# A LayerNorm's base work on GpSimd: started earlier, in whole rows, and with the scaling of its vectors moved from ScalarE

## The chip, the cores and the metric

One core of a Trainium2 chip runs the whole program. The metric is device time in microseconds; the kernel before took 2127.02 us as the median of three runs (2119.79 to 2127.37). Names of the engines: PE is TensorE, DVE is VectorE, ACT is ScalarE, POOL is GpSimd, SP only issues DMAs.

## What is computed

A backbone of two layers with a residual stream that is normalised after each sub-layer (post-norm). There are 512 latent tokens and 256 context tokens of 1024 features in float32. Layer 0 is a gated MLP over chunks, layer 1 a two-way retention of four heads; a squared-ReLU MLP follows each.

```python
for i in range(DEPTH):
    ...
    x = _layernorm(DN_ALPHA * x + g1 * y_l, ln1_g[i], ln1_b[i])
    x = _layernorm(DN_ALPHA * x + g2 * _sq_relu_mlp(x * (1.0 + s2) + sh2, ffn_w1[i], ffn_w2[i]),
                   ln2_g[i], ln2_b[i])
    if need_ctx_out:
        ctx = _layernorm(DN_ALPHA * ctx + g1c * y_c, ln1_g[i], ln1_b[i])
        ctx = _layernorm(DN_ALPHA * ctx + g2c * _sq_relu_mlp(ctx * (1.0 + s2c) + sh2c, ffn_w1[i], ffn_w2[i]),
                         ln2_g[i], ln2_b[i])
```

With xn for the normalised row, the next sub-layer needs two things from a LayerNorm: its input h, in which gain, shift and modulation are folded into a scale and a shift for each feature, and the base of the next sum, alpha * (xn * gain + shift).

## The kernel before

The tokens lie in tiles of 128: `res_lat` has four tiles (1024 features in each partition), `res_ctx` two more in layer 0. Every matrix product is made of three matmuls of values split in two parts, hi and lo (`mm3`, L554 to L558). Weights come by DMA in units of 128x1024; ACT copies the hi part (`split_hi`, L857), DVE subtracts it to get the lo part (`split_lo`, L1127), and PE waits for the lo part (`lo_done`). There are two slots for split units, so a unit is split while PE works on the one before it.

The phases are listed in PHASES: gmlp, ln0a, ffn0, ln0b, heads, ln1a, ffn1, ln1b. In a phase that produces a sum, DVE multiplies each finished PSUM bank by the gate (`drain`, L1234, two `gy` buffers), and POOL adds the result to the residual tile (`add_one`, L1607, one half row of 512 at a time).

The three LayerNorm phases in between, ln0a, ln0b and ln1a, go like this. In the last piece POOL adds the second halves and takes the power -0.5 of each variance (`power`, L1597). ACT (L897), and for the last tiles DVE (L1193), normalise the tiles in place. PE transposes them against an identity (L703), in two groups of tiles: for 768 tokens the latent tiles and then the context tiles, in ln1a tiles 0 and 1 and then 2 and 3 (`LN_GROUPS`). A group has eight steps, one for each 128 features; `ln0.7` and `ln1.7` are the last steps of the two groups. From each PSUM bank ACT makes the hi part of the transposed input hT (L912, L916, L920) and DVE the lo part in `ln_split`: L1216 from PSUM, L1220 `TENSOR_TENSOR` from two tiles in SBUF, L1223 `TENSOR_SCALAR`. The first products of the next phase wait for hT_lo one block of 128 features at a time (`fresh`, L571): in ffn0 the first half of the tokens (up0.0) needs group 0 only and the second half (up0.1) group 1; in the heads phase q0 needs group 0; in ffn1 the first unit needs both groups.

The base of the next sum is made by POOL. The gain and shift vectors lie in `lnbc`, broadcast to all partitions; ACT multiplies them by alpha once (`scale_lnbc`, L887, ahead of the LayerNorm). POOL's `ln` (L1637) waits for that and for all 16 hT_lo blocks of the phase, then does a mul and an add for each half row. In ln0a it has six tiles, in ln0b and ln1a four. Its count `res_base` lets POOL go on with the next sums, SP load the next lnbc and, in the heads, ACT go on.

Each engine carries out its instructions in the order in which they are written; waits are on semaphores.

Of the kernel before, what the change touches and what calls it, by code (L numbers as in the profile page):

```python
# [27 lines left out]
ACT = mybir.ActivationFunctionType  # L28
# [129 lines left out]
def before(kind, phase, i=0):  # L158

    return i * PER[phase][kind] + BASE[phase][kind]  # L160
# [51 lines left out]
def build(nc, w_units, mod0_units, mod1_units, xT_d, x_d, ctx_d, cols_d, cvec_d, wsT_d, bs_d, bv_d, ln_d, decay_d, dist_d, rope_d,  # L212
          small_d, out_d):
    keep = ExitStack()
    with keep:
# [150 lines left out]
        def res(t):  # L366
            return res_lat[:, t, :] if t < LAT else res_ctx[:, t - LAT, :]
# [480 lines left out]
        def _(act):  # L848
# [37 lines left out]

            def scale_lnbc(k, lnbc):  # L887

                act.wait_ge(lnbc_in, 32 * (k + 1))
                nc.scalar.activation(lnbc[:, :, :], lnbc[:, :, :], ACT.Copy, scale=ALPHA).then_inc(lnbc_scaled, 1)  # L890

            def ln(phase, tiles, n_gates, next_phase, split_after=1):
# [89 lines left out]
            for p in range(PIECES_A):  # L982
# [14 lines left out]
                down_splits("gmlp", p, CH)  # L997
            scale_lnbc(0, lnbc0)
            ln("ln0a", TILES0, 4, "ffn0")
# [26 lines left out]
            ffn("ffn0", PIECES_F - 1, 2, HALF0, act_hi0)  # L1026
            scale_lnbc(1, lnbc0)
            ln("ln0b", TILES0, 2, "heads", 0)
# [74 lines left out]
            head(HEADS - 1)  # L1103
            scale_lnbc(2, lnbc1)
            ln("ln1a", LAT, 2, "ffn1")
# [482 lines left out]
        def _(pool):  # L1588
# [20 lines left out]
            def add(phase, i, tiles):  # L1609
                for half in range(2):  # L1610
                    for t in range(tiles):
                        add_one(phase, i, half, t, tiles)
# [19 lines left out]
            def diagonals(phase, layer, part, n):  # L1632
                pool.wait_ge(stage_lo, before("stage", phase))
                for j in range(n):
                    diagonal(layer, part, j)

            def ln(phase, k, lnbc, tiles):  # L1637

                pool.wait_ge(lnbc_scaled, k + 1)
                pool.wait_ge(stage_lo, before("stage", phase) + 2 * KC)  # L1640
                for t in range(tiles):
                    for h in range(2):
                        c = slice(h * 512, (h + 1) * 512)
                        gt(res(t)[:, c], res(t)[:, c], lnbc[:, 0, c], ALU.mult).then_inc(res_mul, 1)
                        pool.wait_ge(res_mul, 2 * (BASE_RES[phase] - TILES0 + t) + h + 1)
                        last = gt(res(t)[:, c], res(t)[:, c], lnbc[:, 1, c], ALU.add)
                    last.then_inc(res_base, 1)

# [17 lines left out]
            for p in range(PIECES_A - 1):  # L1666
                add("gmlp", p, TILES0)
            add_last("gmlp", PIECES_A - 1, TILES0, "ln0a", lambda: diagonals("ln0a", 0, 5, 4))
            ln("ln0a", 0, lnbc0, TILES0)
            pool.wait_ge(res_base, BASE_RES["ln0b"])  # L1670
            with nc.gpsimd.Fori(0, PIECES_F - 1) as p:
                add("ffn0", p, TILES0)
            add_last("ffn0", PIECES_F - 1, TILES0, "ln0b", lambda: diagonals("ln0b", 1, 2, 2))
            ln("ln0b", 1, lnbc0, LAT)
            pool.wait_ge(res_base, BASE_RES["ln1a"])
# [11 lines left out]
            add_last("heads", HEADS - 1, LAT, "ln1a", lambda: diagonals("ln1a", 1, 5, 2))  # L1687
            ln("ln1a", 2, lnbc1, LAT)
            pool.wait_ge(res_base, BASE_RES["ln1b"])
# [6 lines left out]
            gt(res(0), res(0), lnbc1[:, 0, :], ALU.mult).then_inc(res_mul, 1)  # L1696
            pool.wait_ge(res_mul, 2 * (BASE_RES["ln1b"] - TILES0) + 1)
            gt(res(0), res(0), lnbc1[:, 1, :], ALU.add).then_inc(res_base, 1)
# [84 lines left out]
```

## Time and profile before

| | |
|---|---|
| time of the profiled execution | 2127.02 us |
| its span | 2125.2 us |
| granted TensorE clock, mean | 0.989 |
| PE busy (matmuls) | 2063.8 us, 97% |
| DVE busy | 1049.8 us, 49% |
| ACT busy | 599.2 us, 28% |
| POOL busy | 497.7 us, 23% |

Busy times are of the span from the first to the last instruction. The shares are means over stages that differ much: PE is busy nearly everywhere, and the other engines matter where PE waits for them. In the timelines each line has the start, the length, the engine, the line of the kernel, output and inputs with their shapes, and in brackets the idle time before it and what ended that. A row with xN has N instructions run together and their total length. Where two rows of one engine seem to overlap by some 0.1 us, the second had begun while the first ended.

### The profile page before, as it was taken

How to read it: one execution, taken by the hardware profiler on the slowest of the kernel's cores; microseconds unless marked ns; L12 is line 12 of the kernel's file. 1: busy time of each engine (PE TensorE's matmuls, PEld its weight loads, DVE VectorE, ACT ScalarE, POOL GpSimd, SP SyncE). 2: the span in 40 equal slices, each digit the busy share in tenths (PEclk: the TensorE clock that was granted, in tenths of full speed). 3: DMA queues.
4: the chain of work that ended last, by engine and by line, in shares of the span. 5: the costliest groups of instructions: out<-in, count | busy, mean ns of one | idle time of the engine just before them, and what ended most of it. 6: DMA issues, size and time to landing. Idle time of an engine off the chain costs nothing.

```text
span 2125.2 us, 27839 instructions
## 1 busy us (share of the span) xinstructions
PE 2063.8 (97%) x9932; PEld 1719.1 (81%) x9932; DVE 1049.8 (49%) x1527; ACT 599.2 (28%) x856; POOL 497.7 (23%) x381
## 2 busy tenths in 40 slices
PE   6999999999999999999999999999999989999996
PEld 3778899888888888888878878878878867888884
DVE  3335544459443344344483644544543576445446
ACT  2223122225112222221253223223313342332221
POOL 0300302337430232023350020020020037223323
PEclk9999999999999999999999999999999999999998
DMA  9741111123223322333122121121221212222321
GB/s 371 268 162 66 60 60 60 60 99 109 91 87 118 118 81 96 118 118 111 57 75 70 50 91 65 60 85 60 70 75 60 70 60 89 99 97 91 118 90 58
DMA packets 58045, 204.32 MB, mean 96 GB/s; under 512 B 6640, under 2 KB 7024, under 8 KB 57840
## 3 DMA queue, kind: packets, MB, share of 16 engines
q1 hardware_dynamic: 57104, 199.96, 26.9%
q10 hardware_dynamic: 864, 3.28, 0.4%
q8 instruction: 55, 0.90, 0.2%
q14 instruction: 22, 0.18, 0.0%
HBM read 201.12 MB, written 2.10 MB: 96 GB/s over the span
## 4 chain that ended last, share of the span: by engine, by line
PE 93%; issue 2%; DVE 2%; POOL 2%; DMA 1%; ACT 0%; SPq 0%; DVEq 0%; POOLq 0%; ACTq 0%
PE bank L556 30%; PE bank L558 29%; PE bank L557 29%; PE bank L666 2%; PE bank L752 1%; POOL res_lat L1607 1%; DMA mod<-mod_units_d 1%; DVE w_lo L1127 1%; POOL rstd L1597 0%; PE bank L809 0%; PE bank L703 0%; ACT w_hi L857 0%; PE bank L676 0%; DVE res_lat L1289 0%; DVE bst L1179 0%
## 5 line engine op out<-in xcount | busy, mean ns | idle before, releaser
L1127 DVE TENSOR_TENSOR w_lo<-raw,w_hi 128x1024 fp32r<-128x1024 f32 x256 | 349.9, 1367 | 453.0 <-ACT w_hi L857 452.2
L857 ACT ACTIVATE w_hi<-raw 128x1024 fp32r<-128x1024 f32 x256 | 270.3, 1056 | 759.4 <-PE bank L558 758.7
L1607 POOL TENSOR_TENSOR res_lat<-res_lat,gy 128x512 f32<-128x512 f32 x192 | 264.3, 1405 | 891.9 <-DVE gy L1234 882.3
L556 PE MATMUL bank<-hT_hi,w_hi 128*128 128x384 f32 (+2 forms) x1216 | 432.4, 356 | 13.5 <-DVE w_lo L1127 9.1
L558 PE MATMUL bank<-hT_hi,w_lo 128*128 128x384 f32 (+2 forms) x1216 | 427.3, 351 | 0.0
L557 PE MATMUL bank<-hT_lo,w_hi 128*128 128x384 f32 (+2 forms) x1216 | 427.2, 351 | 0.0
L556 PEld LDWEIGHTS bank<-hT_hi,w_hi 128*128 128x128 f32 x1216 | 230.4, 189 | 47.0 <-issue 14.8
L556 PE MATMUL bank<-w_hi,hT_hi 128*128 128x512 f32 x640 | 252.4, 394 | 4.6 <-DVE hT_lo L1136 4.6
L557 PE MATMUL bank<-w_lo,hT_hi 128*128 128x512 f32 x640 | 250.1, 391 | 0.0
L558 PE MATMUL bank<-w_hi,hT_lo 128*128 128x512 f32 x640 | 250.0, 391 | 0.0
L557 PEld LDWEIGHTS bank<-hT_lo,w_hi 128*128 128x128 f32 x1216 | 230.5, 190 | 16.3 <-issue 0.2
L558 PEld LDWEIGHTS bank<-hT_hi,w_lo 128*128 128x128 f32 x1216 | 230.3, 189 | 15.9
L556 PE MATMUL bank<-w_hi,act_hi 128*128 128x512 f32 x576 | 228.4, 396 | 0.0
L558 PE MATMUL bank<-w_hi,act_lo 128*128 128x512 f32 x576 | 227.4, 395 | 0.0
L557 PE MATMUL bank<-w_lo,act_hi 128*128 128x512 f32 x576 | 227.3, 395 | 0.0
L1234 DVE TENSOR_TENSOR gy<-bank,gate_lat 128x512 f32<-128x512 f32 x192 | 131.1, 690 | 102.2 <-POOL res_lat L1607 60.8
L1444 DVE TENSOR_TENSOR stage<-rbuf 128x384 f32<-128x384 f32 (+1 forms) x96 | 67.0, 699 | 225.5 <-ACT rbuf L1013 225.5
L1597 POOL TENSOR_TENSOR rstd<-veps,mhalf 128x1 f32<-128x1 f32 x58 | 34.6, 597 | 522.5 <-DVE veps L1188 522.5
L556 PEld LDWEIGHTS bank<-w_hi,hT_hi 128*128 128x128 f32 x640 | 120.6, 188 | 40.9 <-issue 15.3
L556 PE MATMUL bank<-w_hi,pa_hi 128*128 128x512 f32 x384 | 153.1, 399 | 0.5 <-issue 0.2
L557 PE MATMUL bank<-w_lo,pa_hi 128*128 128x512 f32 x384 | 151.6, 395 | 0.0
L558 PE MATMUL bank<-w_hi,pa_lo 128*128 128x512 f32 x384 | 151.6, 395 | 0.0
(150 smaller groups left out, 2414.8 us busy)
## 6 DMA issues: line engine op xcount, KB each, us to landing
raw<-w_units_d SPq DMA_DIRECT2D x256, 512.0 KB, 3.3
mod<-mod_units_d SPq DMA_DIRECT2D x48, 512.0 KB, 8.3
mod<-mod_units_d SPq DMA_DIRECT2D x64, 384.0 KB, 3.9
lnbc<-ln_d SPq DMA_DIRECT2D x8, 512.0 KB, 5.6
xT<-xT_d SPq DMA_DIRECT2D x4, 768.0 KB, 13.2
dec<-dist_d ACTq DMA_DIRECT2D x4, 768.0 KB, 4.3
res_lat<-x_d SPq DMA_DIRECT2D x1, 2048.0 KB, 14.6
out_d<-res_lat SPq DMA_DIRECT2D x4, 512.0 KB, 3.2
```

The source lines that it names most:

```text
L556: nc.tensor.matmul(out, s_hi, m_hi, start=first, stop=False)
L557: nc.tensor.matmul(out, s_hi, m_lo, start=False, stop=False)
L558: return nc.tensor.matmul(out, s_lo, m_hi, start=False, stop=last)
L666: last = nc.tensor.matmul(bank[rows][tile:tile + 32, 0:w], scT[:, n, :], buf[:, s, block * w:(block + 1) * w], start=n < 2, stop=n >= KC - ...
L752: last = nc.tensor.matmul(bank[4 + h][:, j * P:(j + 1) * P], vtok[:, 3 * h + j, col], wsT[:, g, :], start=True, stop=True)
L857: nc.scalar.activation(w_hi[:, slot(phase, k), :], raw[:, s, :], ACT.Copy).then_inc(hi_done, 1)
L1127: tt(w_lo[:, w, :], raw[:, s, :], f32(w_hi[:, w, :]), ALU.subtract).then_inc(lo_done, 1)
L1234: tt(gy[:, e % 2, :], bank[t][:, :], gate_of(t)[:, half * 512:(half + 1) * 512], ALU.mult)\
L1444: tt(st, r, r, ALU.mult).then_inc(stage_full, 1)
L1597: gt(rstd[:, s:s + 1], veps[:, s:s + 1], mhalf[:, s:s + 1], ALU.pow).then_inc(rstd_ready, 1)
L1607: gt(r, r, gy[:, e % 2, :], ALU.add).then_inc(res_added, 1)
```

## The change

Three edits. `scale_lnbc` goes from ACT to POOL: it is now a `tensor_scalar` over the 128x2048 elements of lnbc, issued ahead of the last piece's adds in ln0a and ln0b and behind them in ln1a. POOL's `ln` waits for each tile's group on PE's last transpose of it instead of the last hT_lo. And it works on whole rows of 1024 instead of halves.

```diff
-            def scale_lnbc(k, lnbc):
-                act.wait_ge(lnbc_in, 32 * (k + 1))
-                nc.scalar.activation(lnbc[:, :, :], lnbc[:, :, :], ACT.Copy, scale=ALPHA).then_inc(lnbc_scaled, 1)
...
-            scale_lnbc(0, lnbc0)
             ln("ln0a", TILES0, 4, "ffn0")
...
-            def ln(phase, k, lnbc, tiles):
+            def scale_lnbc(k, lnbc):
+
+                pool.wait_ge(lnbc_in, 32 * (k + 1))
+                nc.gpsimd.tensor_scalar(lnbc[:, :, :], lnbc[:, :, :], ALPHA, None, ALU.mult)\
+                    .then_inc(lnbc_scaled, 1)
+
+            def ln(phase, k, lnbc, tiles, all_tiles):
 
                 pool.wait_ge(lnbc_scaled, k + 1)
-                pool.wait_ge(stage_lo, before("stage", phase) + 2 * KC)
                 for t in range(tiles):
-                    for h in range(2):
-                        c = slice(h * 512, (h + 1) * 512)
-                        gt(res(t)[:, c], res(t)[:, c], lnbc[:, 0, c], ALU.mult).then_inc(res_mul, 1)
-                        pool.wait_ge(res_mul, 2 * (BASE_RES[phase] - TILES0 + t) + h + 1)
-                        last = gt(res(t)[:, c], res(t)[:, c], lnbc[:, 1, c], ALU.add)
-                    last.then_inc(res_base, 1)
+                    g = [t < t1 for _, t1 in LN_GROUPS[all_tiles]].index(True)
+                    pool.wait_ge(pe_step, step_of(phase, 0, f"ln{g}.{KC - 1}"))
+                    gt(res(t), res(t), lnbc[:, 0, :], ALU.mult).then_inc(res_mul, 1)
+                    pool.wait_ge(res_mul, BASE_RES[phase] - TILES0 + t + 1)
+                    gt(res(t), res(t), lnbc[:, 1, :], ALU.add).then_inc(res_base, 1)
...
             for p in range(PIECES_A - 1):
                 add("gmlp", p, TILES0)
+            scale_lnbc(0, lnbc0)
             add_last("gmlp", PIECES_A - 1, TILES0, "ln0a", lambda: diagonals("ln0a", 0, 5, 4))
...
             add_last("heads", HEADS - 1, LAT, "ln1a", lambda: diagonals("ln1a", 1, 5, 2))
-            ln("ln1a", 2, lnbc1, LAT)
+            scale_lnbc(2, lnbc1)
+            ln("ln1a", 2, lnbc1, LAT, LAT)
```

On POOL's queue at the border of gmlp's third and fourth pieces, ahead of ln0a (`gy` is the gated sum, `modc` the modulation columns), before:

```order
L1607 TENSOR_TENSOR res_ctx<-res_ctx,gy 128x512 x2
L1607 TENSOR_TENSOR res_lat<-res_lat,gy 128x512 x4
L1607 TENSOR_TENSOR res_ctx<-res_ctx,gy 128x512 x2
L1629 TENSOR_TENSOR stage<-ident,modc 128x512 x2
L1629 TENSOR_TENSOR rbuf<-ident,modc 128x512 x2
```

The same place in the changed kernel, where L1599 and L1621 are the old L1607 and L1629:

```order
L1599 TENSOR_TENSOR res_ctx<-res_ctx,gy 128x512 x2
L1632 TENSOR_SCALAR lnbc<-lnbc 128x2048
L1599 TENSOR_TENSOR res_lat<-res_lat,gy 128x512 x4
L1599 TENSOR_TENSOR res_ctx<-res_ctx,gy 128x512 x2
L1621 TENSOR_TENSOR stage<-ident,modc 128x512 x2
L1621 TENSOR_TENSOR rbuf<-ident,modc 128x512 x2
```

The scaling now stands between two pieces of adds. On the same queue at ln1a, before:

```order
L1597 TENSOR_TENSOR rstd<-veps,mhalf 128x1
L1607 TENSOR_TENSOR res_lat<-res_lat,gy 128x512
L1597 TENSOR_TENSOR rstd<-veps,mhalf 128x1 x2
L1644 TENSOR_TENSOR res_lat<-res_lat,lnbc 128x512
L1646 TENSOR_TENSOR res_lat<-res_lat,lnbc 128x512
```

And at ln1a in the changed kernel:

```order
L1589 TENSOR_TENSOR rstd<-veps,mhalf 128x1
L1599 TENSOR_TENSOR res_lat<-res_lat,gy 128x512
L1589 TENSOR_TENSOR rstd<-veps,mhalf 128x1 x2
L1632 TENSOR_SCALAR lnbc<-lnbc 128x2048
L1641 TENSOR_TENSOR res_lat<-res_lat,lnbc 128x1024
L1643 TENSOR_TENSOR res_lat<-res_lat,lnbc 128x1024
```

Here the scaling stands behind the last power and ahead of the base work, whose rows are twice as wide and half as many. The instructions of DVE and PE and their order are the same in both kernels.

## Rows read from the trace of the kernel before

**Rows 1.** Timeline of PE at ln0a: start us, us long, engine, line, operation, count [idle before].

```profile
488.67 0.66 PE L703 MATMUL bank<-ident,res_lat 128*128 128x128 f32 x4 [0.56 <-DVE rbuf L1216]
...
490.83 0.42 PE L556 MATMUL bank<-hT_hi,w_hi 128*128 128x384 f32 x1
...
499.33 0.85 PE L666 MATMUL bank<-mod,scT 128*32 128x384 f32 x8
```

**Rows 2.** Timeline of DVE at ln0a.

```profile
490.19 0.68 DVE L1220 TENSOR_TENSOR hT_lo<-stage,hT_hi 128x512 fp32r<-128x512 f32 x1
490.79 0.48 DVE L1223 TENSOR_SCALAR hT_lo<-rbuf,colB 128x512 fp32r<-128x512 f32 x1
...
493.34 0.41 DVE L1220 TENSOR_TENSOR hT_lo<-stage,hT_hi 128x256 fp32r<-128x256 f32 x1
...
497.11 0.35 DVE L1223 TENSOR_SCALAR hT_lo<-rbuf,colB 128x256 fp32r<-128x256 f32 x1
```

**Rows 3.** Waits: engine and line waited for: us in total, times, longest.

```profile
POOL res_lat L1644 <- DVE hT_lo L1223: 38.5, 3, 14.1
```

**Rows 4.** Timelines of POOL and DVE behind ln0a.

```profile
498.96 2.14 POOL L1646 TENSOR_TENSOR res_lat<-res_lat,lnbc 128x512 f32<-128x512 f32 x1
...
497.62 2.35 DVE L1127 TENSOR_TENSOR w_lo<-raw,w_hi 128x1024 fp32r<-128x1024 f32 x1 [0.16 <-ACT w_hi L857]
499.89 3.19 DVE L1444 TENSOR_TENSOR stage<-rbuf 128x384 f32<-128x384 f32 x2
```

**Rows 5.** Timelines of POOL and DVE at the end of the program.

```profile
2114.09 3.20 POOL L1698 TENSOR_TENSOR res_lat<-res_lat,lnbc 128x1024 f32<-128x1024 f32 x1
...
2106.62 1.47 DVE L1193 TENSOR_SCALAR res_lat<-res_lat,mv,rstd 128x1024 f32<-128x1024 f32 x1
...
2111.74 3.36 DVE L1294 SCALAR_TENSOR_TENSOR res_lat<-res_lat,rstd,lnbc 128x1024 f32<-128x1024 f32 x1
```

**Rows 6.** Timelines of ScalarE, SP and POOL ahead of ln0a, and the page on the load.

```profile
471.18 1.90 ACT L890 ACTIVATE lnbc<-lnbc 128x2048 f32<-128x2048 f32 x1
...
445.43 0.43 SPq L448 DMA_DIRECT2D lnbc<-ln_d  x1
...
lnbc<-ln_d SPq DMA_DIRECT2D x8, 512.0 KB, 5.6
...
459.08 5.05 POOL L1607 TENSOR_TENSOR res_lat<-res_lat,gy 128x512 f32<-128x512 f32 x4 [50.47 <-DVE gy L1234]
```

**Rows 7.** Timelines of POOL and DVE in the first v pieces.

```profile
96.97 5.50 POOL L1654 TENSOR_SCALAR res_ctx<-res_ctx 128x1024 f32<-128x1024 f32 x2
...
90.41 1.22 DVE L1127 TENSOR_TENSOR w_lo<-raw,w_hi 128x1024 fp32r<-128x1024 f32 x1 [4.59 <-ACT w_hi L857]
99.80 2.03 DVE L1127 TENSOR_TENSOR w_lo<-raw,w_hi 128x1024 fp32r<-128x1024 f32 x1 [8.16 <-ACT w_hi L857]
```

**Rows 8.** Timelines of DVE and PE at ln1a.

```profile
1741.32 0.81 DVE L1193 TENSOR_SCALAR res_lat<-res_lat,mv,rstd 128x1024 f32<-128x1024 f32 x1 [0.44 <-POOL rstd L1597]
1742.05 1.22 DVE L1127 TENSOR_TENSOR w_lo<-raw,w_hi 128x1024 fp32r<-128x1024 f32 x1
...
1748.54 0.56 PE L556 MATMUL bank<-hT_hi,w_hi 128*128 128x512 f32 x1 [4.38 <-DVE hT_lo L1220]
...
1761.77 0.50 PE L556 MATMUL bank<-hT_hi,w_hi 128*128 128x512 f32 x1 [0.51 <-DVE w_lo L1127]
```

**Rows 9.** Timelines of PE and DVE at ln0b.

```profile
1072.65 0.89 PE L703 MATMUL bank<-ident,res_lat 128*128 128x128 f32 x4 [0.56 <-DVE rbuf L1216]
...
1076.47 0.48 PE L556 MATMUL bank<-hT_hi,w_hi 128*128 128x512 f32 x1
...
1081.86 0.35 DVE L1223 TENSOR_SCALAR hT_lo<-rbuf,colB 128x256 fp32r<-128x256 f32 x1
...
1084.85 1.25 DVE L1127 TENSOR_TENSOR w_lo<-raw,w_hi 128x1024 fp32r<-128x1024 f32 x1 [2.56 <-ACT w_hi L857]
```

**Rows 10.** Busy time by stretch at ln1a: us, each engine (count), granted clock, DMA, GB/s.

```profile
1748.00:1752.00 4.00, 3.46 (x9) 2.75 (x10) 3.60 (x12) 4.00 (x10) 0.00 (x0) 0.60 0.01 2
```

More of the change, by code:

```diff
@@ L1026, in _ @@
             ffn("ffn0", PIECES_F - 1, 2, HALF0, act_hi0)
-            scale_lnbc(1, lnbc0)
             ln("ln0b", TILES0, 2, "heads", 0)
@@ L1103, in _ @@
             head(HEADS - 1)
-            scale_lnbc(2, lnbc1)
             ln("ln1a", LAT, 2, "ffn1")
@@ L1667, in _ @@
                 add("gmlp", p, TILES0)
+            scale_lnbc(0, lnbc0)
             add_last("gmlp", PIECES_A - 1, TILES0, "ln0a", lambda: diagonals("ln0a", 0, 5, 4))
-            ln("ln0a", 0, lnbc0, TILES0)
+            ln("ln0a", 0, lnbc0, TILES0, TILES0)
             pool.wait_ge(res_base, BASE_RES["ln0b"])
@@ L1672, in _ @@
                 add("ffn0", p, TILES0)
+            scale_lnbc(1, lnbc0)
             add_last("ffn0", PIECES_F - 1, TILES0, "ln0b", lambda: diagonals("ln0b", 1, 2, 2))
-            ln("ln0b", 1, lnbc0, LAT)
+            ln("ln0b", 1, lnbc0, LAT, TILES0)
             pool.wait_ge(res_base, BASE_RES["ln1a"])
@@ L1696, in _ @@
             gt(res(0), res(0), lnbc1[:, 0, :], ALU.mult).then_inc(res_mul, 1)
-            pool.wait_ge(res_mul, 2 * (BASE_RES["ln1b"] - TILES0) + 1)
+            pool.wait_ge(res_mul, BASE_RES["ln1b"] - TILES0 + 1)
             gt(res(0), res(0), lnbc1[:, 1, :], ALU.add).then_inc(res_base, 1)
```

## Prediction

> **What bounds the kernel now.** I read the page first. TensorE (PE) is busy for nearly all of the span, so a wait costs time only where PE itself stands still, and the chain of waits shows where: at the three changes of phase with a LayerNorm (ln0a at 470 to 498 us, ln0b at 1055 to 1083, ln1a at 1731 to 1753). I then read the timeline of those stretches engine by engine. At ln0a the transposes of group 0 are over at 489.33 (488.67 + 0.66), the first matmul of ffn0 starts at 490.83, and both up-projections of its first unit are through at 499.33, when the small modulation matmuls begin [rows 1]. In that stretch PE lives from hand to mouth on hT_lo, and its maker is DVE: per pair of feature blocks one STT from PSUM, one TENSOR_TENSOR stage minus hT_hi and one TENSOR_SCALAR, the last of them ending at 497.46 [rows 2]. PE's matmuls need them block by block. So in each LayerNorm DVE's `ln_split` is what the end hangs on. POOL is idle there: its base work (L1644, L1646) waits for the last hT_lo and starts just behind it; that is the wait of 38.5 us in three pieces [rows 3].
>
> **What happens when POOL and DVE run together.** The timeline right behind 497.6 shows it. DVE's w_lo (1024 columns, 1.22 us alone in rows 7) took 2.35, ending at 499.97; POOL's add, recorded from 498.96, ended at 501.10, 1.13 after DVE was done; DVE's next two L1444 (384 columns) took 3.19 together [rows 4]. Each op ends a fixed time behind one of the other engine: they take turns, one instruction each. The same is to be seen with 1024 columns at the very end: DVE's L1294, recorded from 2111.74, took 3.36 and ended at 2115.10, and POOL's add, recorded from 2114.09, ended at 2117.29, 2.19 behind it [rows 5]. So a POOL tensor_tensor shuts DVE out for 1.13 us at 512 columns and 2.19 at 1024. DVE's TENSOR_SCALAR queues too: one of 1024 columns took 1.47 beside POOL's adds [rows 5] and 0.81 with POOL idle [rows 8]. DVE instructions with a PSUM operand (gy, the STT of `ln_split`) keep their length beside POOL, so an STT runs under a POOL op.
>
> **The change, part by part.**
> Scaling of lnbc. ScalarE loses three ACTIVATEs of 1.90 us [rows 6], behind each of which it waited for nbias anyway, so it gains nothing. POOL gains three TENSOR_SCALARs of 2048 columns: about 5.5 us each, twice the 2.75 of 1024 columns [rows 7]. At ln0a it is queued ahead of the twelve adds of the last piece. The load's second half is issued at 445.43, such loads land in 5.6 us, so the scaling runs from about 451 to 457, and the first add starts at 459.08 [rows 6]: hidden, by 2 us; an overrun would hold back gy and with it the down banks. At ln0b the load was issued a piece earlier and it runs in an idle POOL. At ln1a it stands behind the last rstd, from 1741.3 to 1746.8, beside the w_lo of 1742.05 [rows 8] and the first pairs of `ln_split`. How long this form shuts DVE out is read from the two DVE ops that met it: POOL's six ran back to back, the last two in 5.50 us from 96.97, one each 2.75. So the last started at 99.72, and the w_lo of 99.80 took 2.03, 0.81 more than its own; three earlier, one started at about 88.6, and the w_lo of 90.41, some 1.8 us into it, took just 1.22 [rows 7]. So about 0.9 us of 2.75; for 2048 columns I take 1.9, that is 1.1 us more for the w_lo of 1742.05. The bounds are 0 and the whole instruction, 4.6.
> The Trainium skill ("SBUF — State Buffer", section "Who interferes with whom") says that the pair of ports which VectorE and GpSimd share is an exclusive lock held for the whole instruction, and that a DVE instruction with two SBUF inputs meets it. The tensor_tensor rows agree (2.19 of an op of 1024 columns); the w_lo of 1.22 us in rows 7, begun in the middle of a POOL TENSOR_SCALAR, does not. By the rule ln1a would cost 3.5 us more than I sum below.
>
> The base work: halves joined. 24 muls and 24 adds of 512 columns (and 4 and 4 of the context) become 14 and 14 of 1024. POOL's total hardly changes (2 x 1.13 against 2.19), and POOL's own end is waited for by nobody nearby. But DVE now gets one instruction in per 2.2 us instead of per 1.13.
> The base work: the earlier start. It now waits for PE's last transpose of the tile's group, not for the last hT_lo. This puts all of it beside `ln_split`.
>
> *ln0a.* POOL starts at about 489.5 with 12 ops. DVE then has, in this order, four queueing ops of group 0 (0.6 and 0.4 us for the tt and the ts, their durations in rows 2 less the 0.08 by which such records overlap) and eight of group 1 (0.33 and 0.27). Exactly one POOL op gets ahead of each of the twelve: a pair costs 2 x 2.2 + 1.0 = 5.4 us in group 0 and 2 x 2.2 + 0.6 = 5.0 in group 1, the STTs hidden. 489.5 + 2 x 5.4 + 4 x 5.0 = 520.3 for the last hT_lo, which was there at 497.46. PE's last three matmuls follow (0.53 a block, from 48 matmuls in 8.5 us of rows 1): 521 against 499.33, so 21.7 us. The w_lo of the next unit is ready at 521.4, behind the modulation matmuls: free.
> *ln0b.* 8 ops from 1073.5, since group 0's transposes end at 1073.54 [rows 9]. Four of them go into group 0's last two pairs: 1073.5 + 2 x 5.4 = 1084.3. The fifth delays w_lo (1084.3 + 2.2 + 1.1 = 1087.6), the last three group 1, which then needs 4 pairs x 1.0 + 3 x 2.2, less 0.8 of hidden STTs: 1097.4 for the last hT_lo, against 1082.2 [rows 9]. Behind it come ScalarE's table load and split and DVE's w_lo, which ended at 1086.10 (1084.85 + 1.25) and now ends 15.2 later, at 1101.3. PE wants that unit after its first two, 48 matmuls of 0.23 from 1076.47, at 1087.5 [rows 9]: 1.4 us of slack. So 13.8 us.
> *ln1a.* 8 ops, from 1746.8 (behind the scaling). By then DVE is at its third pair (1.1 us late). One op delays the ts of that pair, to 1749.5; six go into three further pairs, 15.0, to 1764.5; the eighth and the last two pairs take 2.2 + 0.6 + 1.0: 1768.3. PE's first up unit ends one block later at about 1769.2 and the next can start at 1769.5 with its w_lo. Before, its 24 matmuls ran from 1748.54: nine by about 1752.3 [rows 10], the other 15 at 0.23 each (39 of them in the 9.0 us to 1761.26, where the second unit ends) to 1755.7 [rows 8]. That is 13.8 us. The wait of 0.51 behind the second unit [rows 8] goes.
> *The clock.* At ln1a PE stood idle for 4.4 us, the granted clock fell to 0.60 as the mean of the next 4 us, between the levels of 2.4 and 1.2 GHz [rows 10], and nine matmuls cost 3.7 in place of 2.1 (9 x 0.23): 1.6 us. At each of the three stages PE will now run with gaps for 10 to 30 us, so I add this once each, 5; at ln1a the old loss is hidden in DVE's pace and comes again one unit later.
> What goes: DVE no longer has POOL beside it in the first up units (497 to 538 and after). PE had hardly a wait there, so it is worth 0.5 us.
>
> Sum: 21.7 + 13.8 + 13.8 + 5 - 0.5 = 54 us. The profiled execution took 2127.02 us with a span of 2125.2, and it is itself the median of the runs shown. Forecast 2127 + 54 = 2181 us, 2.5% slower.
>
> **The rivals.**
> A. Only DVE's ops with two SBUF inputs queue, not the short TENSOR_SCALARs (0.35 and 0.48 us). For: the one that was seen to queue had 1024 columns. Then one POOL op per pair goes into `ln_split`: at ln0a seven by the w_lo that ends at 508.8 instead of 499.97 (8.6 us for PE), and the other five fall on the first up unit, whose five queueing ops then need 5 x 2.2 + 3.2 = 14 us where PE takes 10: 4 more. ln0b 11, ln1a 13, clock 5, in all 42: 2168.
> B. A joined op lets DVE in half way, as POOL's TENSOR_SCALAR does in rows 7. Holds of 1.1 halve 28 x 2.2 = 62 us of shutting out by 31; slack takes the rest: about 2152. Against: 2.19 in rows 5.
> C. It does not slow down. The place is DVE between 489.5 and 497.5: if a DVE op found there goes ahead of POOL's next one whenever both are ready, DVE keeps its pace and POOL fills the gaps, ends sooner, and takes its load off the up units. Then the time is 2126. It is decided by who gets the turn when DVE has several ops in a row; if DVE's extra wait per op is under 0.1 us, it holds. Against: in rows 4, DVE had two L1444 in a row, and their 3.19 us is two turns of about 0.45 and two POOL ops of 1.13.
> The Trainium skill says in the same section that issue order decides who blocks; with both always ready, that is taking turns, as rows 4 show.
>
> **How the numbers follow.** Forecast 0.65, A 0.15, B 0.12, C 0.08. The likeliest one's own range is 2165 to 2198: down if the start of POOL slips by an op or two per stage (2.2 each), up by the 3.5 us of the scaling and by slower clocks, some 10. Taking in A and B, the range is 2148 to 2198. This kernel's change can be told from none at about 0.5%, 10.6 us. Forecast, A and B lie all above it, C within; a gain of over 10 us has no place to come from, since PE's waits that the change could remove are under 1 us: 0.02 for it, 0.06 for the same, 0.92 for slower.
>
> **What would show it.** Right: in the profile of after, hT_lo's TENSOR_TENSOR and TENSOR_SCALAR at 2.4 to 2.8 us each between 490 and 520, alternating one to one with POOL ops of about 2.6 to 2.8; PE's rows waiting for hT_lo; the first modulation matmuls of ffn0 near 521; lower granted clock there; w_lo at its 1.22 us beyond. For A: the TENSOR_SCALARs keep 0.35 to 0.48 us. For B: about 1.6 us. Wrong: DVE's rows in `ln_split` unchanged, or POOL's first base op not starting until 497.

## The result: 2.7% slower, and the profile after

| | before | after |
|---|---|---|
| median of the runs shown side by side | 2124.76 us (2119.79 to 2127.37) | 2180.68 us (2176.01 to 2188.23) |
| ratio, with its 95% interval | | 1.0269 (1.023 to 1.0309) |
| profiled execution, its span | 2127.02, 2125.2 us | 2179.7, 2177.8 us |
| granted TensorE clock, mean | 0.989 | 0.978 |
| PE busy | 2063.8 us | 2075.6 us |

The forecast was 2181 us. That it meets the median of 2180.68 so closely is in part luck: it stood on 2127.02 us for the kernel before, 2.3 more than the median beside which the change ran, and on a cost of 54 us where the two medians lie 55.9 apart. The page of the profile of after has the new wait in its groups and in its list of waits. Columns of a group: line, engine, operation, operands, count | busy us, mean ns | idle before, and what ended most of it.

```profile
PE 89%; issue 4%; DVE 4%; POOL 2%; DMA 1%; ACT 0%; SPq 0%; DVEq 0%; ACTq 0%; POOLq 0%
...
L556 PE MATMUL bank<-hT_hi,w_hi 128*128 128x384 f32 (+2 forms) x1216 | 436.1, 359 | 51.5 <-DVE hT_lo L1212 26.4
...
L1119 DVE TENSOR_TENSOR w_lo<-raw,w_hi 128x1024 fp32r<-128x1024 f32 x256 | 339.9, 1328 | 458.2 <-ACT w_hi L857 457.3
```

```profile
ACT stage L907 <- DVE hT_lo L1212: 47.5, 11, 10.1
```

Ahead of these matmuls PE now stands idle for 51.5 us in all, where it was 13.5 on the page of before, and 26.4 of them end with L1212, which is `ln_split`'s subtraction (L1220 of before). ScalarE waits 47.5 us for it. Line numbers of DVE are 8 lower than before; POOL's L1644 and L1646 are now L1641 and L1643, and the scaling is L1632.

To see where the 52.6 us between the two spans came from, I cut both traces at the same five instructions: the start of the gate's matmuls (L689, "the gate" below) ahead of ln0a, ln0b and ln1a, the start of PE's first L809 in the first head, and POOL's last block of adds. Before has them at 478.32, 1062.33, 1736.05, 1208.93 and 2101.39 us, after at 477.56, 1084.23, 1769.94, 1246.28 and 2153.94.

| stretch | before | after | difference | predicted |
|---|---|---|---|---|
| ln0a and ffn0 | 584.01 | 606.67 | +22.7 | 21.7 + 1.7 - 0.5 |
| ln0b, to the first head | 146.60 | 162.05 | +15.4 | 13.8 + 1.7 |
| heads | 527.12 | 523.66 | -3.5 | 0 |
| ln1a and ffn1 | 365.34 | 384.00 | +18.7 | 13.8 + 1.6 |
| before the first and behind the last | 502.13 | 501.42 | -0.7 | 0 |

Two rows are as predicted. Two are not: ln1a is 3.3 us dearer, and the heads, which the change does not touch, are 3.5 cheaper in this pair of traces, which hides it in the 52.6. The medians are 55.9 apart, near the 56.1 that the two traces give without that gain.

*ln0a.* Timelines of DVE and POOL in the changed kernel: start, length, then as in [rows 2].

```profile
499.48 0.47 DVE L1208 SCALAR_TENSOR_TENSOR rbuf<-bank,colS,hT_hi 128x256 f32<-128x256 f32 x1
499.87 2.18 DVE L1212 TENSOR_TENSOR hT_lo<-stage,hT_hi 128x256 fp32r<-128x256 f32 x1
501.98 2.44 DVE L1215 TENSOR_SCALAR hT_lo<-rbuf,colB 128x256 fp32r<-128x256 f32 x1
...
499.24 2.53 POOL L1641 TENSOR_TENSOR res_lat<-res_lat,lnbc 128x1024 f32<-128x1024 f32 x1
501.85 2.42 POOL L1643 TENSOR_TENSOR res_lat<-res_lat,lnbc 128x1024 f32<-128x1024 f32 x1
504.23 2.40 POOL L1641 TENSOR_TENSOR res_lat<-res_lat,lnbc 128x1024 f32<-128x1024 f32 x1
```

The two DVE instructions took 0.41 and 0.35 in [rows 2]; now each ends just behind a POOL instruction. The SCALAR_TENSOR_TENSOR, which reads PSUM, keeps its 0.47. A pair of blocks takes 4.86 us (the next one starts at 504.34). The last hT_lo ended at 519.00 (516.56 + 2.44). PE on the same stretch, and the windows (busy us and count of each engine, granted clock, DMA):

```profile
516.69 0.69 PE L556 MATMUL bank<-hT_hi,w_hi 128*128 128x384 f32 x1 [1.17 <-DVE hT_lo L1212]
...
519.06 0.69 PE L556 MATMUL bank<-hT_hi,w_hi 128*128 128x384 f32 x1 [1.04 <-DVE hT_lo L1215]
...
520.32 2.52 PE L666 MATMUL bank<-mod,scT 128*32 128x384 f32 x12
...
510.00:520.00 10.00, 5.59 (x15) 3.44 (x13) 10.00 (x6) 0.49 (x1) 8.70 (x4) 0.50 0.00 0
520.00:524.00 4.00, 4.00 (x21) 1.81 (x20) 3.07 (x6) 2.37 (x4) 0.00 (x0) 0.69 0.58 154
524.00:528.00 4.00, 4.00 (x25) 4.00 (x24) 0.59 (x2) 0.49 (x1) 0.00 (x0) 1.00 0.99 368
```

PE waits about a microsecond for every block. With such gaps the granted clock is 0.50, the lower level of 1.2 GHz, and it is back at 2.4 GHz from 524. While PE waits for DVE that costs next to nothing; what counts is what PE loses in the 4 us behind 520, at 0.69.

*ln1a.* POOL, DVE and PE of the changed kernel:

```profile
1775.16 5.37 POOL L1632 TENSOR_SCALAR lnbc<-lnbc 128x2048 f32<-128x2048 f32 x1
1780.61 2.67 POOL L1641 TENSOR_TENSOR res_lat<-res_lat,lnbc 128x1024 f32<-128x1024 f32 x1
...
1775.21 5.86 DVE L1185 TENSOR_SCALAR res_lat<-res_lat,mv,rstd 128x1024 f32<-128x1024 f32 x1 [0.44 <-POOL rstd L1589]
1780.99 3.37 DVE L1119 TENSOR_TENSOR w_lo<-raw,w_hi 128x1024 fp32r<-128x1024 f32 x1
...
1781.12 3.67 PE L703 MATMUL bank<-ident,res_lat 128*128 128x128 f32 x16 [5.68 <-DVE res_lat L1185]
1802.68 0.77 PE L556 MATMUL bank<-hT_hi,w_hi 128*128 128x512 f32 x1 [17.89 <-DVE hT_lo L1212]
...
1809.49 0.39 PE L558 MATMUL bank<-hT_hi,w_lo 128*128 128x512 f32 x1
```

Here is the part that I had not seen. The scaling and the normalising of the last tile (L1193 in [rows 8], 0.81 us) are released by the same event, the last rstd. POOL was first by 0.05 us, and the normalising took 5.86: the whole of the scaling and its own length. PE's transposes of group 1 wait for it. Then w_lo stands behind the first product of the base work. The row of 1809.49 is the last matmul of the first unit.

### The profile page after: what moved, and what is told of

Read it like the earlier page. It is cut to its first block, busy times and chain, and to the rows that moved or that the text cites. A ratio compares the mean times of both kernels' runs of the same rounds, so it can differ in the third digit from the quotient of the medians.

```text
span 2177.8 us, 27811 instructions
## 1 busy us (share of the span) xinstructions
PE 2075.6 (95%) x9932; PEld 1724.4 (79%) x9932; DVE 1075.8 (49%) x1527; ACT 594.8 (27%) x853; POOL 493.2 (23%) x356
## 3 DMA queue, kind: packets, MB, share of 16 engines
q1 hardware_dynamic: 57104, 199.96, 26.4%
## 4 chain that ended last, share of the span: by engine, by line
PE 89%; issue 4%; DVE 4%; POOL 2%; DMA 1%; ACT 0%; SPq 0%; DVEq 0%; ACTq 0%; POOLq 0%
PE bank L556 29%; PE bank L558 28%; PE bank L557 28%; PE bank L666 2%; DVE hT_lo L1215 2%; PE bank L752 1%; POOL res_lat L1599 1%; DVE w_lo L1119 1%; DMA mod<-mod_units_d 1%; DVE rbuf L1208 0%; POOL rstd L1589 0%; PE bank L809 0%; ACT w_hi L857 0%; PE bank L676 0%; DVE res_lat L1281 0%
## 5 line engine op out<-in xcount | busy, mean ns | idle before, releaser
L1119 DVE TENSOR_TENSOR w_lo<-raw,w_hi 128x1024 fp32r<-128x1024 f32 x256 | 339.9, 1328 | 458.2 <-ACT w_hi L857 457.3
L556 PE MATMUL bank<-hT_hi,w_hi 128*128 128x384 f32 (+2 forms) x1216 | 436.1, 359 | 51.5 <-DVE hT_lo L1212 26.4
L1599 POOL TENSOR_TENSOR res_lat<-res_lat,gy 128x512 f32<-128x512 f32 x192 | 264.4, 1406 | 910.8 <-DVE gy L1226 901.2
L1436 DVE TENSOR_TENSOR stage<-rbuf 128x384 f32<-128x384 f32 (+1 forms) x96 | 57.8, 603 | 241.6 <-ACT rbuf L1007 241.6
## 6 DMA issues: line engine op xcount, KB each, us to landing
xT<-xT_d SPq DMA_DIRECT2D x4, 768.0 KB, 13.6
res_lat<-x_d SPq DMA_DIRECT2D x1, 2048.0 KB, 13.8
```

The lines of the kernel that those rows point to most:

```text
L556: nc.tensor.matmul(out, s_hi, m_hi, start=first, stop=False)
L1119: tt(w_lo[:, w, :], raw[:, s, :], f32(w_hi[:, w, :]), ALU.subtract).then_inc(lo_done, 1)
L1436: tt(st, r, r, ALU.mult).then_inc(stage_full, 1)
L1599: gt(r, r, gy[:, e % 2, :], ALU.add).then_inc(res_added, 1)
```

## Experiments

Each was timed in turn with the kernel before on the same chip: the first four on one chip beside 2125.41 us (13 runs), the last four on another beside 2121.7 us (18 runs). Ratios are against that neighbour. Differences by stretch come from the cuts named above, in one profiled execution of each against the one trace of before (2127.02 us). They do not add up to the difference of the medians: that trace is 5.3 us above the neighbour of the last four, and the trace with memsets (2134.8 us) is the slowest of its ten.

| kernel | median us | ratio (95%) | ln0a | ln0b | heads | ln1a |
|---|---|---|---|---|---|---|
| early start, halves | 2154.8 | 1.0135 (1.0117 to 1.0153) | +9.4 | +12.2 | -0.9 | +9.5 |
| whole rows, late start | 2145.3 | 1.0096 (1.0079 to 1.0113) | +10.7 | +2.7 | -2.4 | +6.4 |
| scaling on POOL alone | 2128.73 | 1.0015 (1.0001 to 1.0029) | +1.6 | -0.6 | -1.1 | +6.3 |
| after, scaling on ScalarE | 2178.8 | 1.0252 (1.0232 to 1.0272) | +22.8 | +15.5 | -0.7 | +14.7 |
| early start, quarters | 2131.57 | 1.0051 (1.0034 to 1.0067) | +1.7 | +3.3 | -6.6 | +1.5 |
| after without the base work | 2129.06 | 1.0029 (1.0018 to 1.004) | -0.1 | -0.9 | -2.2 | +4.6 |
| after, scaling later at ln1a | 2177.05 | 1.0261 (1.0244 to 1.0278) | +22.7 | +15.4 | -6.8 | +18.4 |
| after, memsets as base work | 2127.3 | 1.0023 (1.0011 to 1.0035) | +1.6 | +1.1 | +0.5 | +4.9 |

**The parts of the change, one at a time.** The early start alone, to the kernel before:

```diff
-                pool.wait_ge(stage_lo, before("stage", phase) + 2 * KC)
                 for t in range(tiles):
+                    g = [t < t1 for _, t1 in LN_GROUPS[all_tiles]].index(True)
+                    pool.wait_ge(pe_step, step_of(phase, 0, f"ln{g}.{KC - 1}"))
                     for h in range(2):
```

> The kernel before with one part of the change: the base work starts behind PE's last transpose of the group, still in halves of 512 columns, scaling on ScalarE. Theory 1 (POOL and DVE take turns, one instruction each, so the early start puts POOL's holds of 1.13 us into ln_split): at ln0a twelve holds, the last hT_lo some 10 us later than before, ln0b 10, ln1a 13, clock 3: about +35 us over before. Rival W (the doubled width is what costs, the earlier start is harmless): within 10 us of before.

Measured: 29.4 us more, 5.6 under the number that I had set; ln1a took +9.5 where 13 stood. It is far outside rival W's 10. Timeline of DVE in this kernel at ln0a:

```profile
497.88 0.47 DVE L1216 SCALAR_TENSOR_TENSOR rbuf<-bank,colS,hT_hi 128x256 f32<-128x256 f32 x1
498.28 1.10 DVE L1220 TENSOR_TENSOR hT_lo<-stage,hT_hi 128x256 fp32r<-128x256 f32 x1
499.30 1.36 DVE L1223 TENSOR_SCALAR hT_lo<-rbuf,colB 128x256 fp32r<-128x256 f32 x1
```

Each of the two stands behind one POOL instruction of 512 columns; the pair costs 1.10 - 0.41 + 1.36 - 0.35 = 1.70 us more, against 3.86 with whole rows (2.18 - 0.41 + 2.44 - 0.35).

Whole rows with the late start:

```diff
-                    for h in range(2):
-                        c = slice(h * 512, (h + 1) * 512)
-                        gt(res(t)[:, c], res(t)[:, c], lnbc[:, 0, c], ALU.mult).then_inc(res_mul, 1)
...
+                    gt(res(t), res(t), lnbc[:, 0, :], ALU.mult).then_inc(res_mul, 1)
```

> The kernel before with one part of the change: base ops of 1024 columns, but started behind the last hT_lo as before, scaling on ScalarE. Theory 1: ln_split is untouched; DVE's ops in the first up units are each held 2.19 instead of 1.13 us, five to a unit at ln0a (14 us of DVE against 10 of PE) and three at ln1a (9 against 5.5): DVE falls behind PE in the first two or three units, +8 to +18 us over before. Rival W: most of the 55 us. Rival N (these waits are all hidden): 0 to +2.

Measured: 19.9 us more, a little above what I had expected. DVE and PE behind ln0a in this kernel:

```profile
496.71 3.44 DVE L1127 TENSOR_TENSOR w_lo<-raw,w_hi 128x1024 fp32r<-128x1024 f32 x1 [0.18 <-ACT w_hi L857]
500.08 5.41 DVE L1444 TENSOR_TENSOR stage<-rbuf 128x384 f32<-128x384 f32 x2
505.41 5.42 DVE L1136 TENSOR_TENSOR act_lo<-stage,act_hi 128x384 fp32r<-128x384 f32 x2
...
514.24 0.44 PE L556 MATMUL bank<-hT_hi,w_hi 128*128 128x384 f32 x1 [2.74 <-DVE w_lo L1127]
...
528.18 0.44 PE L556 MATMUL bank<-hT_hi,w_hi 128*128 128x384 f32 x1 [3.00 <-DVE w_lo L1127]
```

With halves the two L1444 took 3.19 [rows 4] and PE did not notice; at 5.41 DVE can no longer keep up with the first up units, and PE waits twice for w_lo, 5.7 us. The other 5.0 of the stretch's 10.7 are mostly the granted clock, some 4 by my estimate: it was 0.92 from 490 to 500, 0.66 from 515 to 520 and 0.74 from 530 to 535, where before had 1.00 (0.08 x 10 + 0.34 x 5 + 0.26 x 5 = 3.8). So the late base work was hidden only because it was cut small. The two costs of the base work nearly add up: 29.4 + 19.9 = 49.3 against the whole without the scaling, 2178.8 - 2125.4 = 53.4.

The scaling alone, moved to POOL in the kernel before, at the same three places as in the change:

```diff
-            def scale_lnbc(k, lnbc):
-                act.wait_ge(lnbc_in, 32 * (k + 1))
-                nc.scalar.activation(lnbc[:, :, :], lnbc[:, :, :], ACT.Copy, scale=ALPHA).then_inc(lnbc_scaled, 1)
...
+                nc.gpsimd.tensor_scalar(lnbc[:, :, :], lnbc[:, :, :], ALPHA, None, ALU.mult)\
+                    .then_inc(lnbc_scaled, 1)
```

> The kernel before with one part of the change: the scaling of lnbc on POOL, base work late and in halves. Reading of the trace after: at ln1a DVE's TENSOR_SCALAR of the last tile starts 0.05 us behind POOL's scaling and is held for all 5.4 us of it, +5 us and a clock loss of up to 2: +5 to +8 us over before. The step as predicted (0.9 us of 2.75 held): +1 us.

Measured: 3.3 us more (0.2 to 6.2 by the interval), under the 5 to 8 that I had expected for the whole and over the +1 of the step as predicted, but not clear of either; the stretch of ln1a of its profiled execution, +6.3, lies in the 5 to 8. The +1.6 at ln0a is the clock and not the scaling: it was 0.90 and 0.87 from 480 to 490 and 490 to 495, long after the scaling, where before had 1.00. POOL and DVE at ln0a and at ln1a:

```profile
451.06 5.38 POOL L1632 TENSOR_SCALAR lnbc<-lnbc 128x2048 f32<-128x2048 f32 x1 [43.68 <-DMA lnbc<-ln_d]
...
453.35 2.44 DVE L1119 TENSOR_TENSOR w_lo<-raw,w_hi 128x1024 fp32r<-128x1024 f32 x1 [5.00 <-ACT w_hi L857]
...
1739.84 5.37 POOL L1632 TENSOR_SCALAR lnbc<-lnbc 128x2048 f32<-128x2048 f32 x1
...
1739.90 5.86 DVE L1185 TENSOR_SCALAR res_lat<-res_lat,mv,rstd 128x1024 f32<-128x1024 f32 x1 [0.44 <-POOL rstd L1589]
```

DVE's TENSOR_SCALAR is shut out to the end of the scaling, here too. The w_lo of 453.35, with two inputs in SBUF, is let in before the end: 453.35 + 2.44 - 1.22 is 454.57, and the scaling ran to 456.44.

The change with its scaling left on ScalarE:

```diff
-                pool.wait_ge(lnbc_in, 32 * (k + 1))
-                nc.gpsimd.tensor_scalar(lnbc[:, :, :], lnbc[:, :, :], ALPHA, None, ALU.mult)\
+                act.wait_ge(lnbc_in, 32 * (k + 1))
+                nc.scalar.activation(lnbc[:, :, :], lnbc[:, :, :], ACT.Copy, scale=ALPHA)\
                     .then_inc(lnbc_scaled, 1)
```

> The changed kernel with the scaling back on ScalarE: early start, whole rows. If the three parts are about additive and ln1a lost 5 us by the held TENSOR_SCALAR: 3 to 7 us under the changed kernel, +48 to +52 over before. If the scaling was never in the way: the same as the changed kernel.

Measured: 1.0252 against 1.0269, intervals that overlap, and 53.4 over before, 1.4 above my range. The stretches tell more: ln0a and ln0b as in after, ln1a +14.7 in place of +18.7, and the normalising took 0.82 in this trace. That is the missing piece, 4.0 us net: the first unit began 27.73 us behind the gate (1800.36 from 1772.63) in place of 32.74, 5.0 earlier, and then took 1.1 longer at the low clock. By these two traces the scaling at the other two places costs nothing. It does hold DVE there: at ln0b in after it held a TENSOR_SCALAR of 128x16 (L1158, from 1016.22) for 5.34 us, but the stretches of ln0b with and without it are alike (+15.4, +15.5), so there was slack.

**Is it one turn per instruction, or POOL's total work?** The early start again, in quarters:

```diff
-                    for h in range(2):
-                        c = slice(h * 512, (h + 1) * 512)
+                    for h in range(4):
+                        c = slice(h * 256, (h + 1) * 256)
```

> The kernel before with the early start of the base work alone, and that work cut into quarters of 256 columns (56 products and 56 sums); the scaling stays on ScalarE. Halves with the early start cost 29.4 us (+9.4, +12.2 and +9.5 in the three stages), whole rows 51.8. Theory 1 (strict turns: each DVE instruction waits for one whole POOL instruction): an instruction of 256 columns shuts DVE out for about 0.6 us, so each of the twelve short DVE instructions of ln0a waits 0.6 in place of 1.1; ln0a about +4 to +6, ln0b +5 to +8, ln1a +4 to +6, together 2142 us (2138 to 2147). Theory 2 (what counts is POOL's total work beside DVE, however it is cut): the same as halves or more, 2155 us or above.

Measured: 2131.57 us, 0.5% over the kernel before. It is far below halves (1.35%), which refutes the theory of POOL's total work and goes with turns. But my number was too high: 2142 stood for 17 us over the kernel before as the first four had it, and 9.9 were measured over its neighbour here. DVE and POOL at ln0a show why:

```profile
494.12 0.47 DVE L1216 SCALAR_TENSOR_TENSOR rbuf<-bank,colS,hT_hi 128x256 f32<-128x256 f32 x1
494.51 0.57 DVE L1220 TENSOR_TENSOR hT_lo<-stage,hT_hi 128x256 fp32r<-128x256 f32 x1
495.00 0.82 DVE L1223 TENSOR_SCALAR hT_lo<-rbuf,colB 128x256 fp32r<-128x256 f32 x1
...
493.88 0.92 POOL L1645 TENSOR_TENSOR res_lat<-res_lat,lnbc 128x256 f32<-128x256 f32 x1
494.88 0.79 POOL L1647 TENSOR_TENSOR res_lat<-res_lat,lnbc 128x256 f32<-128x256 f32 x1
```

One of POOL's two turns per pair now falls nearly whole under the SCALAR_TENSOR_TENSOR of 0.47, which does not queue. A pair costs 0.16 + 0.47 = 0.63 us more, where halves cost 1.70. I had counted a full turn for each of the two. The stretches add up to 6.5 us without the heads, though the base work still starts beside `ln_split`.

**Is it the base work, and what in it?** The changed kernel with each product and sum cut to one column (the base of the next sum is left out):

```diff
-                    gt(res(t), res(t), lnbc[:, 0, :], ALU.mult).then_inc(res_mul, 1)
+                    gt(res(t)[:, 0:1], res(t)[:, 0:1], lnbc[:, 0, 0:1], ALU.mult).then_inc(res_mul, 1)
```

> The kernel after with each product and each sum of the base work cut to one column, so the base of the next sum is left out of the result; start, order, waits and scaling on POOL as in after. Theory 1 (the instructions of the base work beside the splits are the whole cost but for the scaling): the stages ln0a and ln0b fall back to the kernel before or 1 to 2 us below it (nothing shares the first up units either), ln1a stays 4 to 6 us above it by the scaling; 2123 to 2130 us. Theory 2 (the earlier start, the waits or the moved scaling cost something by themselves, or the granted clock): over 2140 us. It also says how much any placing of this work could gain at most.

Measured: 2129.06 us, in the range of theory 1, and 7.4 over its neighbour. With the same start, waits and scaling, ln0a and ln0b are back at the kernel before; only ln1a keeps 4.6 us, the scaling. It also says how little a better placing of the base work could win over the kernel before: by these traces 0.1 and 0.9 us in the two stretches without the scaling on the path, and at ln1a the 6.3 of the scaling alone less these 4.6, 1.7. What the 7.4 hold beyond these stretches no trace places.

The changed kernel with POOL equally busy but only writing: five memsets of the whole row for each product and sum of a tile (its result is not the base; the memsets overwrite the row):

```diff
-                    gt(res(t), res(t), lnbc[:, 0, :], ALU.mult).then_inc(res_mul, 1)
...
+                    for n in range(4):
+                        nc.gpsimd.memset(res(t), float(n + 1)).then_inc(res_mul, 1)
+                        pool.wait_ge(res_mul, 4 * (BASE_RES[phase] - TILES0 + t) + n + 1)
+                    nc.gpsimd.memset(res(t), 5.0).then_inc(res_base, 1)
```

> The kernel after with every product and sum of the base work replaced: per row, five POOL memsets of the 1024 columns in turn, so POOL is as busy at the same place but only writes (the base of the next sum is left out of the result, and the memsets destroy the row). Theory 1 (it is POOL's reading of SBUF with two inputs that takes the port from DVE): DVE's two-input instructions and its short TENSOR_SCALARs in the splits keep 0.3 to 0.6 us; the time is as without the base work, 2123 to 2132 us. Theory 2 (any POOL instruction holds the port for its length): each of DVE's short instructions waits for one memset of about 1 us, near the cost of halves with the early start: 2150 us or above. In between, 2135 to 2148, if only the TENSOR_SCALARs are held, as the normalising one was by POOL's scaling.

Measured: 2127.3 us, as theory 1 has it. DVE and POOL at ln0a:

```profile
492.65 1.00 DVE L1215 TENSOR_SCALAR hT_lo<-rbuf,colB 128x512 fp32r<-128x512 f32 x1
...
493.96 0.41 DVE L1212 TENSOR_TENSOR hT_lo<-stage,hT_hi 128x256 fp32r<-128x256 f32 x1
494.30 0.40 DVE L1215 TENSOR_SCALAR hT_lo<-rbuf,colB 128x256 fp32r<-128x256 f32 x1
...
489.20 4.17 POOL L1642 MEMSET res_lat<- 128x1024 f32 x4 [5.20 <-PE bank L703]
493.43 1.12 POOL L1644 MEMSET res_lat<- 128x1024 f32 x1
```

DVE's subtraction keeps its 0.41 with a memset beside it. The TENSOR_SCALAR is held now and then (1.00 in place of 0.48 at 492.65), and mostly not (0.40). So a POOL that is busy but only writes does not shut out the instructions with two inputs; the products and sums, which read, do. The Trainium skill ("SBUF — State Buffer", section "Who interferes with whom") says the same: a DVE instruction with two SBUF inputs contends with a GpSimd instruction that reads SBUF, and not with one that only writes it. This trace agrees, 0.41 us beside 2.18.

**The scaling at ln1a.** The changed kernel with the scaling held until PE's last transpose:

```diff
+            pool.wait_ge(pe_step, step_of("ln1a", 0, f"ln1.{KC - 1}"))
             scale_lnbc(2, lnbc1)
```

> The kernel after, with the scaling at ln1a held until PE's last transpose of group 1, so that it does not run beside the normalising instruction of the last tile; the base work starts behind it, some 3 us later than in after. Theory 1 (a DVE TENSOR_SCALAR is shut out for the whole of POOL's 5.4 us scaling, two-input instructions for the first half at most): the normalising instruction takes 0.81 us again in place of 5.86 and group 1's transposes are early; but the scaling now meets w_lo and the first pairs, whose first TENSOR_SCALAR of hT_lo waits for the rest of it: it gains 0 to 4 us of the 18.7 at ln1a, 2177 to 2181 us. Theory 2 (the misjudged 4 us of ln1a are not the scaling but the base work or the clock): ln1a stays at +18 or more and the time within 1 us of after.

Measured: 1.0261 against 1.0269, no difference that these intervals can tell, and +18.4 against +18.7 in the stretch. POOL and DVE:

```profile
1774.37 5.37 POOL L1632 TENSOR_SCALAR lnbc<-lnbc 128x2048 f32<-128x2048 f32 x1 [2.96 <-PE bank L703]
...
1771.44 0.81 DVE L1185 TENSOR_SCALAR res_lat<-res_lat,mv,rstd 128x1024 f32<-128x1024 f32 x1 [0.44 <-POOL rstd L1589]
...
1774.69 3.60 DVE L1212 TENSOR_TENSOR hT_lo<-stage,hT_hi 128x256 fp32r<-128x256 f32 x1
1778.21 1.67 DVE L1215 TENSOR_SCALAR hT_lo<-rbuf,colB 128x256 fp32r<-128x256 f32 x1
```

The normalising is free again at 0.81, but the scaling takes from the next two: 3.60 - 0.41 + 1.67 - 0.35 = 4.5 us, against 5.05 before. The rows of DVE and POOL are those of theory 1, though the time and the stretch alone would fit theory 2 as well; that the 4 us are the scaling rests on the kernel with ScalarE's scaling (14.7), not on this one. At both places tried beside DVE's chain of short instructions the scaling of 5.4 us costs 4.5 to 5.

## Why the prediction came out as it did

*What bounds the kernel: right.* The path runs through `ln_split` in all three stages; without the base work 7.4 of the 55.9 us are left, 4.6 of them in the stretch of ln1a, and with a POOL that only writes 5.6.

*One POOL instruction gets ahead of each queueing DVE instruction, TENSOR_SCALARs too: right.* Pairs of 4.86 us against the 5.0 of the sum, made of 2.18 and 2.44 where 2.4 to 2.8 stood. Rival A (the short TENSOR_SCALARs do not queue) is refuted by the 2.44 us of L1215, rival B (let in half way) by the same rows, rival C (DVE keeps its pace) by all of them.

*ln0a: right.* The last hT_lo ended at 519.00 (forecast 520.3), the modulation matmuls came at 520.32 (forecast 521): counted from the gate, 42.76 us against 21.01 before, 21.75 later.

*ln0b: right.* The rows at the end of it:

```profile
1118.82 0.34 DVE L1215 TENSOR_SCALAR hT_lo<-rbuf,colB 128x256 fp32r<-128x256 f32 x1
1121.79 2.36 DVE L1119 TENSOR_TENSOR w_lo<-raw,w_hi 128x1024 fp32r<-128x1024 f32 x2 [2.56 <-ACT w_hi L857]
...
1123.07 0.80 PE L556 MATMUL bank<-hT_hi,w_hi 128*128 128x512 f32 x1 [6.24 <-DVE w_lo L1119]
```

The last hT_lo ended at 1119.16, 34.93 from the gate, where before it was 19.88: 15.05 later, forecast 15.2. ScalarE's split and DVE's w_lo (1121.79, against 1084.85 in [rows 9]) follow, and PE waits for it.

*ln1a: wrong in the term of the scaling.* The prediction took "1.1 us more for the w_lo of 1742.05", bounds 0 and 4.6, and nothing else. The last hT_lo ended 36.27 us behind the gate (1806.21) against 16.24 before (1752.29): 20.0 later, forecast 16.0. The missing 4.0 is 5.05 (5.86 - 0.81) less the 1.1; with the scaling on ScalarE the last hT_lo ended 31.54 behind the gate (1804.17), 4.7 earlier. The rows of the last hT_lo and of the end of the first unit, before, and the last hT_lo after:

```profile
1751.95 0.34 DVE L1223 TENSOR_SCALAR hT_lo<-rbuf,colB 128x256 fp32r<-128x256 f32 x1
...
1755.43 0.39 PE L558 MATMUL bank<-hT_hi,w_lo 128*128 128x512 f32 x1
```

```profile
1805.86 0.35 DVE L1215 TENSOR_SCALAR hT_lo<-rbuf,colB 128x256 fp32r<-128x256 f32 x1
```

Two things failed. The place: [rows 8] hold, right ahead of w_lo, the L1193 that starts at the very event that starts the scaling, and its row stood there with 0.81 us; I looked at w_lo alone. And the kind: from a w_lo that was let in early [rows 7] I took a price for all of DVE's instructions, and a TENSOR_SCALAR pays the whole length. By the rule of the Trainium skill that the prediction cited beside it ("SBUF — State Buffer", section "Who interferes with whom"), an exclusive lock for the whole instruction, the term would have been about 3.5 us dearer; for the TENSOR_SCALAR the trace agrees with that rule (5.05 of 5.37), for the instruction with two inputs it does not (454.57 in the kernel with the scaling alone, 1.87 before the end).

*The clock, 5 us in all: about half of it.* At ln0a the stretch cost 22.7 and the modulation matmuls were 21.75 late, which leaves 0.9 where 1.7 less the 0.5 of relief had been set. At ln0b 15.4 less 13.6 (15.05 less the slack of 1.4) leaves 1.8. At ln1a nothing was added: the first unit's 24 matmuls took 6.8 us (1802.68 to 1809.49), as before (1748.54 to 1755.43, 6.9), because they start at the low clock in both, 0.52 in the 4 us from 1802 and 0.60 in [rows 10].

*ln1a, the rest of its sum: two more misses, which nearly cancel.* The prediction let PE's first unit end one block behind the last hT_lo, so that 16.0 us on DVE's side became 13.8 for PE. It had five of POOL's eight instructions fall among the pairs of group 1, with PE following block by block. But the held normalising had put DVE back to its first pair, so all eight fell on w_lo and on group 0, and group 1 ran at its old pace. The first unit's last matmul then started 3.3 us behind the last hT_lo, as before (3.1), and 20.2 us later from the gate: the 13.8 of the prediction, the 4.0, and 2.4 for this. Against that stand the 1.6 of clock that did not come, and 1.5 that PE won back in the units behind, where its wait of 0.51 for w_lo went, as forecast, and POOL no longer works beside DVE. Together: 4.0 + 2.4 - 1.6 - 1.5 = 3.3, the difference in the table.

*Not foreseen: the heads, -3.5 us.* At each border of two heads PE waits 2.4 to 3.4 us for w_lo, in all five traces below. What the granted clock then does differs. It is given for windows of 8 us behind the three borders:

| kernel | clock behind border 1, 2, 3 | heads against before |
|---|---|---|
| before | 0.84, 0.79, 0.62 | 0 |
| after | 1.00, 1.00, 0.79 | -3.5 |
| early start, quarters | 1.00, 1.00, 1.00 | -6.6 |
| after, scaling later | 1.00, 1.00, 1.00 | -6.8 |
| after, memsets | 0.79, 0.79, 0.62 | +0.5 |

The first such matmul of before and of after, and a window of 40 us around and behind it in each. A window has its length, the busy time and count of PE (for after of the other engines too), then the granted clock, the share of the DMA and GB/s:

```profile
1240.60 0.76 PE L556 MATMUL bank<-hT_hi,w_hi 128*128 128x512 f32 x1 [2.70 <-DVE w_lo L1127]
...
1238.00:1278.00 40.00, 37.40 (x181) 0.96 0.26 86
```

```profile
1278.06 0.47 PE L556 MATMUL bank<-hT_hi,w_hi 128*128 128x512 f32 x1 [2.87 <-DVE w_lo L1119]
...
1277.00:1317.00 40.00, 38.94 (x194) 33.25 (x195) 19.80 (x27) 9.15 (x12) 1.71 (x1) 1.00 0.26 86
```

The same matmul takes 0.76 behind a wait of 2.70 us and 0.47 behind one of 2.87. The heads are faster by roughly as much as the clock is higher, and kernels that do the same there stand on both sides; in the one trace of before it is 0.84, 0.79 and 0.62 behind three like waits. An edit is not needed for a difference of this size: the 31 executions of the kernel before beside the experiments spread from 2118.01 us, with a mean granted clock of 0.992, to 2127.68, with 0.989. Why the clock holds in one execution and not in another stayed open, and no trace shows in which stretch those 31 differ; so that the 3.5 us have nothing to do with the edit is likely, not shown.

So the total of 54 against the 52.6 of the two traces is two errors that nearly cancel: 3.3 too little at ln1a, 3.5 too much with the heads. Against the 55.9 of the medians the cost was 1.9 too low, and the start from 2127.02 made up for it. The mechanism was right; that the last microseconds fit is luck.

## What to carry to other kernels

Before an idle GpSimd is given work beside a chain of short VectorE instructions on the path, multiply: each VectorE instruction with two SBUF inputs, and each TENSOR_SCALAR, then lasts up to one GpSimd instruction longer, if that one reads SBUF. So what counts is the length of a single GpSimd instruction more than the work in total. The best place measured here is that of the kernel before, behind the chain and in halves. If such work must run beside the chain, cut it until one piece about fits under an instruction of VectorE that reads PSUM: quarters cost 0.5% here, halves 1.35%, whole rows 2.5%. And when an instruction is moved, look at everything that its releasing event starts on the other engine, not only at the transfer or split that one has in mind.

## What the runs showed of the hardware that was not expected

A VectorE instruction with two SBUF inputs got in 1.86 or 1.87 us before the recorded end of a GpSimd TENSOR_SCALAR, at both lengths seen. For 5.37 us: let in at 454.57 against an end of 456.44 (scaling alone), and at 1777.88 (1778.29 less 0.41) against 1779.74 (scaling later). For 2.75 us, in the kernel before: w_lo at 99.80 took 2.03 and so began at 100.61, and POOL's pair ended at 102.47, 1.86 later [rows 7]. The w_lo of 90.41 in the same rows came 1.8 us into a POOL instruction, in its last microsecond, and ran free. That is why a part of 2.75 us looked like a third and was no guide to 5.37: the hold is the length less 1.87. A VectorE TENSOR_SCALAR is held to within 0.3 us of the end (5.86, 5.86 and 1.67 us above). What POOL does in those 1.87 us no run here shows; that it has finished reading and still writes would fit the memsets.
